# One operand of 512 columns for both halves of v's weights, and one copy out of PSUM for each tile

## The chip, the cores and the metric

The kernel runs on one core of a Trainium2 chip. The metric is the time of one execution in microseconds (us); the time before is the median of three runs.

## The reference

One layer of a diffusion backbone is computed for 1024 latent tokens (8 tiles of 128) and 256 context tokens (2 tiles), of width 1024. What matters here is the input projection, whose columns are split into u, q, k, v, g and the gate's rank columns r:

```
hx = _rmsnorm(x, norm1) * (1 + cx1) + sx1          # the same for the context, hc
ux, qx, kx, vx, gx, lgx = _split_proj(hx @ w_in, w_gk2, b_gk)
logit = einsum('blnr,nrk->nblk', r, w_gk2) + b_gk   # r: 2 x 16 columns of hx @ w_in
lg = log_sigmoid(logit) / 16
... chunked gated linear attention over q, k, v, lg; a pooling mixer over u
... @ w_out, gated residual, RMSNorm, router, top-2 mixture of 16 experts, final RMSNorm
```

v has 512 columns for each token of all ten tiles. Everything is float32.

## The kernel before

Each engine has its own program, written out by hand, and the programs meet at semaphores. An engine works strictly in its own order.

**Products.** For float32 accuracy each operand is split into a high part (fp32r) and a low part (the rest), and a product is three matmuls: high x high, high x low, low x high. `hx` is [hx_h, hx_l], a tile's transposed tokens, 8 pieces k of 128 rows each. The weights w_in are brought in eight parts of 256 columns: parts 0 and 1 are v's halves, 2 and 3 u's, then k, q and two of g. A part is loaded raw, its high part is made by ScalarE (`part_high`, line 889) or, for u's first part (m = 2), by VectorE (`piece_high`, line 1256), and its low part by VectorE (`part_low`, line 1260). The high part of v's half 0 lies in `high`, and u's first high part is written over it; v's half 1 has a place of its own, `high_v1`. The wait ahead of the write is `piece_free`: for m = 2 it is `proj_done` >= `part_end[0]` = 19, that is, products 0 to 18 done.

**Steps.** The products are numbered by `groups`: n = 0 to 19 are v, n = 2t + h for tile t and half h; 20 to 27 are u, then k, q and g. The three engines each run a loop over these steps n and hang other work on them. TensorE's loop (from line 2141) does `proj(n)`, then, where the step has them: `turn_rows` of a later tile (transposes, line 1942; tile 5 after step 6, tile 6 after 8, tile 7 after 10, tile 8 after 12, tile 9 after 14), `late_turn` (line 2115; after steps 8, 13, 17, 20, 22, ...), `rank_rows` (line 2021; after 7, 15, 18), `logits` (line 2093; two tiles each, after 16, 18, 20, 22, 24) and `cumulate` (line 2103; one tile, from step 18 on). `turn_rows(t)` waits until VectorE has scaled row t (line 1233) and until tile t - 1 has been copied out. `logits(pair)` waits for `softplus` of 2 x pair tiles. v's first four tiles also have a lead pass over k = 0 to 3 (`half_highs`, `half_lows`, line 2066) that runs while the modulation weights are still coming; `proj` (line 2047) then does k = 4 to 7. Tiles 4 to 9 are done whole in `proj`, 24 matmuls of 256 columns for a half.

**VectorE's loop** (from line 1434) has a fixed order within a step: outputs of a turned tile (line 1240), rank rows (1337), evacuations, scaling of a row, the low part of a tile (1251), late row (1328), softplus (1349; tile n - 17 at step n), the highs and lows of a weight part, and then pieces ("quarters") of the late modulation sum (`late_sum`, lines 1309 and 1311, the weights of each quarter loaded by DMA when the quarter before the last is done). At step 18 stand softplus 1, the two highs and two lows of u's first part, and quarter 13; at step 19 the rank rows, softplus 2 and quarters 14 and 15; at step 20 softplus 3 and quarters 16 and 17. `late_turn(i)` on TensorE waits for quarter 4i + 3, and quarter 4i + 4 waits for `late_turn(i)`.

**ScalarE** copies v, u and g out of PSUM (`evacuate`, line 934), does the decays' functions (lines 899 to 903) and the highs. For tiles 0 to 3 both halves of a tile share one bank and leave it in one copy; for tiles 4 to 9 each half has a bank, 0 or 1 in turn, and a copy of its own.

Of the kernel before, what the change touches and what calls it, by code (L numbers as in the profile page):

```python
# [23 lines left out]
F32 = mybir.dt.float32  # L24
I32 = mybir.dt.int32
F32R = mybir.dt.float32r
ALU = mybir.AluOpType
ACT = mybir.ActivationFunctionType
AX = mybir.AxisListType

P = 128
D = 1024
KC = D // P
NX = 8
NCT = 2
NT = NX + NCT
# [6 lines left out]
HALF = 512  # L43
# [9 lines left out]
HC = HALF // 2  # L53
QUARTERS = ([-1, 3, 5, 6] + [5 + q for q in range(4, 14)] + [19, 19] + [20 + q // 2 for q in range(16)])
MID = P // 2
NH = 4
# [23 lines left out]
def hybrid_block(nc, x, c, ctx_in, c_ctx, w_mod, b_mod, norm1, norm2, w_in, w_gk2, b_gk, w_pool,  # L80
                 pool_scale, gla_gain, w_out, w_router, router_bias, w1, w3, w2, norm_f, inv_counts, out):
    with ExitStack() as stack:
# [11 lines left out]
        def at(off, pattern=None, n=None, **dims):  # L94
            v = arena[:, off:off + n]
            return v.rearrange(pattern, **dims) if pattern else v
# [4 lines left out]
        PART = KC * HC  # L101
        O_T = PART
        with nc.sbuf_tensor("low_even", [P, PART], F32R) as low_even, nc.sbuf_tensor("hx_h", [P, NT, KC, P], F32R) as hx_h, \
                nc.sbuf_tensor("hx_l", [P, NT, KC, P], F32R) as hx_l, nc.sbuf_tensor("low_odd", [P, PART], F32R) as low_odd, nc.sbuf_tensor("high", [P, PART], F32R) as high_part:
            pass
        hx = [hx_h, hx_l]
        O_L = O_T + NT * D
        O_ODD = O_T + NT * 2 * D
        raw_part = [at(0, None, PART), at(O_ODD, None, PART)]
        low_part = [low_even, low_odd]  # L110
        early_mod = [at(off, "p (k n) -> p k n", UNIT, k=KC) for off in (O_T, O_T + 4 * D, O_L, O_L + 4 * D)]
        with nc.sbuf_tensor("lead_l", [P, O_L], F32), nc.sbuf_tensor("hx_f", [P, NT, KC, P], F32) as hx_f:
# [5 lines left out]
        O_Q = O_F + 4096  # L118
# [4 lines left out]
        vals = at(O_V, "p (t n) -> p t n", NT * HALF, t=NT)  # L123
# [13 lines left out]
            pass  # L137
        with nc.sbuf_tensor("lead_r", [P, O_U + 3456], F32), nc.sbuf_tensor("rank_parts", [P, KC, 2, RANK2], F32R) as w_r2:
            pass
        with nc.sbuf_tensor("lead_v1", [P, O_Q + 4 * HALF], F32), nc.sbuf_tensor("high_v1", [P, PART], F32R) as high_v1:  # L140
            pass
        with nc.sbuf_tensor("lead_q", [P, O_G], F32), nc.sbuf_tensor("high_q", [P, PART], F32R) as high_q:
            pass
        raw_u0 = at(O_U + 256, None, PART)
        high_of = {1: high_v1, 5: high_q}
        sq0 = at(O_U + 256, None, D)
        small_rows = at(O_U + 1280, None, P)[0:85]
# [180 lines left out]

        def bank_of(n):

            if n < 2 * NH:
                return (0, 1, 4, 5)[n // 2]
            return n % 2 if n < RING else n % PB

        def columns_of(n):

            return slice((n % 2) * HC, (n % 2 + 1) * HC) if n < 2 * NH else slice(0, HC)

        def bank_before(n):

            if n < 2 * NH + 2:
                return -2 if n < 2 * NH else 2 * (n % 2) + 1
            return n - 2 if n < RING + 2 else {RING + 2: -1, RING + 3: -1}.get(n, n - PB)

        def rows_of(n):
# [55 lines left out]
        def half_no(t, part):  # L401

            return t + 1 if part == 0 else NH + t + 1
# [9 lines left out]
        for n, g in enumerate(groups):  # L413
            on_act = g[0] in "ugv"
            if on_act:
                na += 0 if n % 2 and n < 2 * NH else 1
                evac[n] = ("ev_a", na)
            else:
                nv += 1
                evac[n] = ("ev_v", nv)  # L420
# [414 lines left out]
        def _(act):  # L835
# [80 lines left out]

            def evacuate(n):
                g = groups[n]
                if evac[n][0] != "ev_a" or (n < 2 * NH and n % 2 == 0):
                    return  # L920
                ev(n)
                if g[0] == "v":
                    out_ap, func = vals[:, g[2], g[1] * HC:(g[1] + 1) * HC], ACT.Copy
                    if n < 2 * NH:
                        out_ap = vals[:, g[2], :]
                elif g[0] == "u":
                    if g[1:] == (2, 0):
                        act.wait_ge(S["lg_done"], NT)
                    out_ap, func = uT[:, g[1], g[2] * HALF:(g[2] + 1) * HALF], ACT.Copy
                else:  # L930
                    if g[1:] == (0, 0):
                        act.wait_ge(S["late_used"], len(QUARTERS))
                    out_ap, func = gate[:, g[2], g[1] * HC:(g[1] + 1) * HC], ACT.Silu
                act.activation(out_ap, ps[:, bank_of(n), 0:HALF if g[0] == "u" or n < 2 * NH else HC], func).then_inc(S["ev_a"], 1)

            def scale_row(t):
                act.wait_ge(S["pow_ready"], t + 1)
# [283 lines left out]
        def _(dve):  # L1221
# [187 lines left out]
            def evacuate(n):  # L1409
                g = groups[n]  # L1410
                if evac[n][0] != "ev_v":
                    return
                dve.wait_ge(S["proj_done"], n + 1)
                if g[0] == "v":
                    dve.tensor_copy(vals[:, g[2], g[1] * HC:(g[1] + 1) * HC], ps[:, bank_of(n), 0:HC]).then_inc(S["ev_v"], 1)
                    return
                a, (t0, m) = g[1], tok_groups[g[2]]
                if g[1:] == (0, 2):
                    dve.wait_ge(S["cum_read"], NT)
                for d in range(2):  # L1420
                    proj_out = ps[:, bank_of(n), 0:m * P].rearrange("p (t i) -> p t i", i=P)
                    if g[0] == "k":
                        kd = kdec[:, t0:t0 + m, d, a, :]
                        ins = dve.tensor_tensor(kd, proj_out, kd, ALU.mult)
                    else:
                        qd = qdec[:, t0:t0 + m, d, a, :]
                        ins = dve.scalar_tensor_tensor(out=qd, in0=proj_out, scalar=DK ** -0.5, in1=qd,  # L1427
                                                       op0=ALU.mult, op1=ALU.mult)
                ins.then_inc(S["ev_v"], 1)
# [495 lines left out]
        def _(pe):  # L1925
# [85 lines left out]
            def rank_rows(n):  # L2011
# [10 lines left out]
                                        hx[part][:, first:first + count, k, :], start=(k == 0 and part == 0), stop=(k == KC - 1 and part == 1))  # L2022
                ins.then_inc(S["r_done"], 1)

            def proj(n):

                g, m = groups[n], part_of[n]
                if bank_before(n) >= 0:
                    s, v = evac[bank_before(n)]
                    pe.wait_ge(S[s], v)  # L2030
                elif n >= NV:
                    pe.wait_ge(S["sp_ready"], NT)
                w = [p_[:, :].rearrange("p (k n) -> p k n", k=KC) for p_ in (high_for(m), low_part[m % 2])]
                if g[0] == "v" and g[1] == 0:
                    pe.wait_ge(S["hx_low"], half_no(g[2], 1))
                if by_rows(m):
                    t, out_ap = g[2], ps[:, bank_of(n), columns_of(n)]
                else:
                    c, (t0, count) = g[1] % 2, tok_groups[g[2]]
                    pe.wait_ge(S["part_split"], 2 * m + c + 1)  # L2040
                    out_ap = ps[:, bank_of(n), 0:count * P]
                for k in range(4 if n < 2 * NH else 0, KC):
                    if by_rows(m) and n == part_first[m] and k % 4 == 0:
                        pe.wait_ge(S["part_split"], split_no(m, k // 4))
                    for i, (x_, w_) in enumerate(((0, 0), (0, 1), (1, 0))):
                        if by_rows(m):
                            ins = pe.matmul(out_ap, hx[x_][:, t, k, :], w[w_][:, k, :],  # L2047
                                            start=(k == 0 and i == 0), stop=(k == KC - 1 and i == 2 and (n % 2 == 1 or n >= 2 * NH)))
                        else:
                            ins = pe.matmul(out_ap, w[w_][:, k, c * P:(c + 1) * P], hx[x_][:, t0:t0 + count, k, :],  # L2050
                                            start=(k == 0 and i == 0), stop=(k == KC - 1 and i == 2))
                    if k == 3 and n + 1 == part_end[m] and m == 6:
                        ins.then_inc(S["half_used"], 1)
                ins.then_inc(S["proj_done"], 1)

            def half_pass(t, h, x_, w_):

                if x_ == 1:
                    pe.wait_ge(S["hx_low"], half_no(t, 0))
                elif h == 0 and w_ == 0:  # L2060
                    pe.wait_ge(S["hx_high"], half_no(t, 0))
                if t == 0 and x_ == 0:
                    pe.wait_ge(S["part_split" if w_ else "part_high"], split_no(h, 0))
                w = (low_part[h] if w_ else high_for(h))[:, :].rearrange("p (k n) -> p k n", k=KC)
                for k in range(4):
                    pe.matmul(ps[:, bank_of(2 * t + h), columns_of(2 * t + h)], hx[x_][:, t, k, :], w[:, k, :],  # L2066
                              start=(h == 0 and k == 0 and x_ == 0 and w_ == 0), stop=False)

            def half_highs(t):

                for h in range(2):
                    half_pass(t, h, 0, 0)
                    half_pass(t, h, 0, 1)
                    if t == 0:
                        half_pass(t, h, 1, 0)

            def half_lows(t):

                for h in range(2):
                    half_pass(t, h, 1, 0)  # L2080

            def logits(pair):
                if pair == 0:
# [401 lines left out]
```

## Time and profile before

| | us |
|---|---|
| median of 3 runs | 901.26 (900.67 to 901.73) |
| span of the profiled execution, first to last instruction | 899.0 |
| TensorE busy | 867.7 (97%) |
| VectorE busy | 637.7 (71%) |
| ScalarE busy | 409.8 (46%) |
| GpSimd busy | 186.8 (21%) |
| DMA, mean | 217 GB/s |

Only the span is recorded of the profiled execution; the median of the runs lies 2.3 us above it. In a timeline a row gives the start and the duration of an instruction (or of several alike, xN); the brackets hold how long its engine was idle before it and what ended that. Matmuls overlap in time, so their pace is read from start to start. PE is TensorE, DVE VectorE, ACT ScalarE, POOL GpSimd.

### The profile page before, as it was taken

What the parts mean: (1) busy time and instruction counts of PE and PEld (TensorE: products, weight loads), DVE (VectorE), ACT (ScalarE), POOL (GpSimd) and SP (SyncE); (2) the same over time, 40 slices, a digit from 0 to 9 for tenths busy, and PEclk for the clock granted to TensorE, in tenths of its full rate; (3) what the DMA queues carried; (4) which work ended last, traced back from release to release, by engine and by line L of the source; (5) the groups of instructions that cost most, each with busy time, mean ns of one, the idle gap of its engine ahead of it and who ended that gap; (6) DMA issues with size and microseconds to landing.
All of it is one profiled execution on the core that took longest, in us unless ns stands there. A gap on an engine that the chain in (4) does not pass through costs nothing.

```text
span 899.0 us, 15366 instructions
## 1 busy us (share of the span) xinstructions
PE 867.7 (97%) x5532; PEld 737.1 (82%) x5533; DVE 637.7 (71%) x907; ACT 409.8 (46%) x574; POOL 186.8 (21%) x225
## 2 busy tenths in 40 slices
PE   8999999999999999999799999999999999999993
PEld 6789878888996667887688888988898888888882
DVE  1678755699767657567885578499846647599995
ACT  3584456111225422222524265476634525477782
POOL 4042001100000010110042233133313222234333
PEclk9999999999999999999979999999999999999997
DMA  9954566511035123123957969799989587599994
GB/s 342 340 176 125 172 194 196 156 47 48 1 141 188 47 95 117 72 94 125 387 198 227 324 183 359 216 333 377 376 258 314 178 243 239 183 342 376 373 365 160
DMA packets 81844, 195.27 MB, mean 217 GB/s; under 512 B 4407, under 2 KB 12812, under 8 KB 81802
## 3 DMA queue, kind: packets, MB, share of 16 engines
q1 hardware_dynamic: 70656, 158.87, 49.7%
q0 software_dynamic: 8272, 25.84, 11.5%
q10 hardware_dynamic: 2874, 10.01, 2.8%
q8 instruction: 27, 0.44, 0.2%
q14 instruction: 15, 0.12, 0.0%
HBM read 169.57 MB, written 25.71 MB: 217 GB/s over the span
## 4 chain that ended last, share of the span: by engine, by line
PE 84%; DVE 11%; issue 2%; POOL 1%; ACT 1%; DMA 1%; ACTq 0%; POOLq 0%; DVEq 0%
PE ps L2386 28%; PE ps L2047 9%; PE ps L2397 9%; PE ps L2050 7%; PE ps L2402 4%; PE ps L2380 2%; PE ps L2247 2%; PE ps L2238 1%; PE ps L2239 1%; PE ps L2240 1%; DVE arena L1380 1%; PE ps L2189 1%; PE ps L2103 1%; PE ps L2021 1%; PE ps L2066 1%
## 5 line engine op out<-in xcount | busy, mean ns | idle before, releaser
L2386 PE MATMUL ps<-w3h,xTh 128*128 128x256 f32 x368 | 105.9, 288 | 0.0
L2386 PE MATMUL ps<-w3h,xTl 128*128 128x256 f32 x368 | 104.1, 283 | 0.0
L2386 PE MATMUL ps<-w3l,xTh 128*128 128x256 f32 x368 | 104.1, 283 | 0.0
L1112 ACT ACTIVATE w1h<-raw 128x2048 fp32r (+1 forms) x32 | 61.1, 1912 | 60.5 <-PE ps L2402 40.3
L1811 DVE TENSOR_TENSOR w1l<-raw,w1h 128x2048 fp32r<-128x2048 f32 x30 | 68.6, 2286 | 26.9 <-ACT w1h L1112 26.9
L2386 PE MATMUL ps<-w2h,hTh 128*128 128x512 f32 x184 | 77.1, 419 | 0.5
L1112 ACT ACTIVATE w2h<-raw 128x2048 fp32r (+1 forms) x32 | 61.3, 1917 | 28.3 <-PE ps L2386 25.2
L1811 DVE TENSOR_TENSOR w3l<-raw,w3h 128x2048 fp32r<-128x2048 f32 x32 | 73.1, 2287 | 0.0
L745 POOL DMA_INDIRECT x_rows<-arena,block_dst x21 | 49.9, 2374 | 109.2 <-DVE arena L1829 109.2
L2397 PE MATMUL ps<-w1h,xTh 128*128 128x512 f32 x184 | 72.4, 393 | 0.0
L2386 PE MATMUL ps<-w2l,hTh 128*128 128x512 f32 x184 | 72.2, 392 | 0.0
L2386 PE MATMUL ps<-w2h,hTl 128*128 128x512 f32 x184 | 72.2, 392 | 0.0
L2397 PE MATMUL ps<-w1l,xTh 128*128 128x512 f32 x184 | 72.1, 392 | 0.0
L1112 ACT ACTIVATE w3h<-raw 128x2048 fp32r (+1 forms) x32 | 61.2, 1917 | 23.3 <-PE ps L2386 22.0
L1811 DVE TENSOR_TENSOR w2l<-raw,w2h 128x2048 fp32r<-128x2048 f32 x32 | 71.7, 2283 | 0.0
L2386 PEld LDWEIGHTS ps<-w3l,xTh 128*128 128x128 f32 x368 | 70.5, 192 | 0.9
L2386 PEld LDWEIGHTS ps<-w3h,xTh 128*128 128x128 f32 x368 | 70.4, 191 | 0.9
L2386 PEld LDWEIGHTS ps<-w3h,xTl 128*128 128x128 f32 x368 | 70.5, 191 | 0.0
L730 POOL COPY block_tok<-slot_tok 128x1 int32 (+1 forms) x22 | 25.3, 1152 | 154.7 <-PE ps L2380 154.7
L2047 PE MATMUL ps<-high,hx_h 128*128 128x256 f32 x192 | 55.5, 289 | 0.4 <-DVE arena L1427 0.4
L2047 PE MATMUL ps<-high,hx_l 128*128 128x256 f32 x192 | 54.2, 282 | 0.0
L2402 PE MATMUL ps<-w1h,xTl 128*128 128x512 f32 x184 | 49.2, 389 | 0.0
(411 smaller groups left out, 2147.7 us busy)
## 6 DMA issues: line engine op xcount, KB each, us to landing
raw<-in_w_dram SPq DMA_DIRECT2D x48, 2048.0 KB, 12.3
arena<-in_w_mod_dram SPq DMA_DIRECT2D x32, 512.0 KB, 4.0
arena<-in_x_dram SPq DMA_DIRECT2D x16, 512.0 KB, 9.5
arena<-in_w_mod_dram SPq DMA_DIRECT2D x3, 2048.0 KB, 13.9
arena<-in_w_in_dram SPq DMA_DIRECT2D x6, 1024.0 KB, 6.8
x_rows<-arena ACTq DMA_DIRECT2D x9, 512.0 KB, 2.9
hx_rows<-arena ACTq DMA_DIRECT2D x9, 512.0 KB, 4.4
wo_f<-in_w_out_dram SPq DMA_DIRECT2D x2, 2048.0 KB, 8.6
```

What stands on the lines that cost most here:

```text
L730: pool.tensor_copy(block_tok[:, :], slot_tok[:, bass.ds(b, 1)]).then_inc(S["tok_ready"], 1)
L745: pool.indirect_dma_start(out=x_dram, out_offset=bass.IndirectOffsetOnAxis(ap=block_dst[:, s:s + 1], axis=0), in_=ysb[:, 0, :], in_offset= ...
L1112: act.activation(half_of(j, w_hi[j][:, :], k), half_of(j, raw[:, bass.ds(base, UNIT)], k), ACT.Copy).then_inc(w_high[j], 1)
L1380: link(dve, sc, dve.tensor_tensor(dst[:, lo:lo + n, :], src[:, lo:lo + n, :], src[:, lo + L // 2:lo + L // 2 + n, :], ALU.add))
L1811: dve.tensor_tensor(half_of(j, w_lo[j][:, :], k), half_of(j, raw[:, bass.ds(base, UNIT)], k), half_of(j, w_hi[j][:, :], k).bitcast(F32), A ...
L2047: ins = pe.matmul(out_ap, hx[x_][:, t, k, :], w[w_][:, k, :], start=(k == 0 and i == 0), stop=(k == KC - 1 and i == 2 and (n % 2 == 1 or n ...
L2050: ins = pe.matmul(out_ap, w[w_][:, k, c * P:(c + 1) * P], hx[x_][:, t0:t0 + count, k, :], start=(k == 0 and i == 0), stop=(k == KC - 1 and ...
L2247: ins = pe.matmul(ps[:, 5 + h, :], g_f[:, t, (k - NG) * P:(k - NG + 1) * P], out_w[h][:, k, :], start=False, stop=(k == KC - 1))
L2380: ins = pe.transpose(ps[:, k // 4, (k % 4) * P:(k % 4 + 1) * P], xg[:, k * P:(k + 1) * P], ident[:, :])
L2386: ins = pe.matmul(out_ap, parts[l][:, lhs], w_parts[w][:, cols], start=start and n == 0, stop=stop and n == 2)
L2397: pe.matmul(ps[:, 2, :], xTh[:, k * P:(k + 1) * P], w[:, k * HALF:(k + 1) * HALF], start=(k == 0 and w is w1h), stop=False)
L2402: ins = pe.matmul(ps[:, 2, :], xTl[:, k * P:(k + 1) * P], w1h[:, k * HALF:(k + 1) * HALF], start=False, stop=(k == KC - 1))
```

## The change

The high parts of v's two halves become one tensor `high_both` with two slots, at the same addresses as `high` and `high_v1` before, and `v_high` is a view of it with both halves' 256 columns for a piece k. From tile 1 on, a high part of v is multiplied as one operand of 512 columns: `half_highs` and `half_lows` do so in the lead passes of tiles 1 to 3, and a new function `both_halves(t)` does the rest of tiles 1 to 9, for each k one matmul high x high of 512 columns, two of high x low with 256 columns, and one low x high of 512 columns. Tile 0 stays as it is. `both_halves(t)` runs at step 2t + 1; at the even steps 2, 4, ... 18 `proj` returns with nothing done. It counts `proj_done` up by 2 at its end. Each tile of v now has one whole bank (`bank_of`, `columns_of`, `bank_before`), and ScalarE copies it out at once, 512 columns wide, after the odd step. The other lines of the diff name the same places of memory by tensors of their own.

```diff
--- before.py
+++ after.py
@@ -101,12 +101,16 @@
         PART = KC * HC
         O_T = PART
         with nc.sbuf_tensor("low_even", [P, PART], F32R) as low_even, nc.sbuf_tensor("hx_h", [P, NT, KC, P], F32R) as hx_h, \
-                nc.sbuf_tensor("hx_l", [P, NT, KC, P], F32R) as hx_l, nc.sbuf_tensor("low_odd", [P, PART], F32R) as low_odd, nc.sbuf_tensor("high", [P, PART], F32R) as high_part:
+                nc.sbuf_tensor("hx_l", [P, NT, KC, P], F32R) as hx_l, nc.sbuf_tensor("low_odd", [P, PART], F32R) as low_odd, nc.sbuf_tensor("high_columns", [P, PART], F32):
             pass
         hx = [hx_h, hx_l]
         O_L = O_T + NT * D
         O_ODD = O_T + NT * 2 * D
-        raw_part = [at(0, None, PART), at(O_ODD, None, PART)]
+        with nc.sbuf_tensor("raw_even", [P, PART], F32) as raw_even:
+            pass
+        with nc.sbuf_tensor("raw_lead", [P, O_ODD], F32), nc.sbuf_tensor("raw_odd", [P, PART], F32) as raw_odd:
+            pass
+        raw_part = [raw_even[:, :], raw_odd[:, :]]
         low_part = [low_even, low_odd]
         early_mod = [at(off, "p (k n) -> p k n", UNIT, k=KC) for off in (O_T, O_T + 4 * D, O_L, O_L + 4 * D)]
         with nc.sbuf_tensor("lead_l", [P, O_L], F32), nc.sbuf_tensor("hx_f", [P, NT, KC, P], F32) as hx_f:
@@ -137,11 +141,15 @@
             pass
         with nc.sbuf_tensor("lead_r", [P, O_U + 3456], F32), nc.sbuf_tensor("rank_parts", [P, KC, 2, RANK2], F32R) as w_r2:
             pass
-        with nc.sbuf_tensor("lead_v1", [P, O_Q + 4 * HALF], F32), nc.sbuf_tensor("high_v1", [P, PART], F32R) as high_v1:
-            pass
         with nc.sbuf_tensor("lead_q", [P, O_G], F32), nc.sbuf_tensor("high_q", [P, PART], F32R) as high_q:
             pass
-        raw_u0 = at(O_U + 256, None, PART)
+        with nc.sbuf_tensor("high_lead", [P, O_ODD + PART], F32), nc.sbuf_tensor("high_both", [P, 2, O_Q + 4 * HALF - O_ODD - PART], F32R) as high_both:
+            pass
+        high_part, high_v1 = high_both[:, 0, 0:PART], high_both[:, 1, 0:PART]
+        v_high = high_both[:, :, 0:PART].rearrange("p h (k n) -> p h k n", k=KC)
+        with nc.sbuf_tensor("raw_lead_u", [P, O_U + 256], F32), nc.sbuf_tensor("raw_u", [P, PART], F32) as raw_u:
+            pass
+        raw_u0 = raw_u[:, :]
         high_of = {1: high_v1, 5: high_q}
         sq0 = at(O_U + 256, None, D)
         small_rows = at(O_U + 1280, None, P)[0:85]
@@ -328,18 +336,21 @@
 
         def bank_of(n):
 
-            if n < 2 * NH:
-                return (0, 1, 4, 5)[n // 2]
+            if n < NV:
+                return (0, 1, 4, 5, 0, 1)[n // 2] if n < 2 * NH + 4 else n // 2 % 2
             return n % 2 if n < RING else n % PB
 
         def columns_of(n):
 
-            return slice((n % 2) * HC, (n % 2 + 1) * HC) if n < 2 * NH else slice(0, HC)
+            return slice((n % 2) * HC, (n % 2 + 1) * HC) if n < NV else slice(0, HC)
 
         def bank_before(n):
 
-            if n < 2 * NH + 2:
-                return -2 if n < 2 * NH else 2 * (n % 2) + 1
+            if n < NV:
+                t = n // 2
+                return -2 if t < NH else 2 * (t - NH if t < NH + 2 else t - 2)
+            if n < NV + 2:
+                return NV - 4 + 2 * (n - NV)
             return n - 2 if n < RING + 2 else {RING + 2: -1, RING + 3: -1}.get(n, n - PB)
 
         def rows_of(n):
@@ -413,7 +424,7 @@
         for n, g in enumerate(groups):
             on_act = g[0] in "ugv"
             if on_act:
-                na += 0 if n % 2 and n < 2 * NH else 1
+                na += 0 if n % 2 and n < NV else 1
                 evac[n] = ("ev_a", na)
             else:
                 nv += 1
@@ -916,13 +927,11 @@
 
             def evacuate(n):
                 g = groups[n]
-                if evac[n][0] != "ev_a" or (n < 2 * NH and n % 2 == 0):
+                if evac[n][0] != "ev_a" or (n < NV and n % 2 == 0):
                     return
                 ev(n)
                 if g[0] == "v":
-                    out_ap, func = vals[:, g[2], g[1] * HC:(g[1] + 1) * HC], ACT.Copy
-                    if n < 2 * NH:
-                        out_ap = vals[:, g[2], :]
+                    out_ap, func = vals[:, g[2], :], ACT.Copy
                 elif g[0] == "u":
                     if g[1:] == (2, 0):
                         act.wait_ge(S["lg_done"], NT)
@@ -931,7 +940,7 @@
                     if g[1:] == (0, 0):
                         act.wait_ge(S["late_used"], len(QUARTERS))
                     out_ap, func = gate[:, g[2], g[1] * HC:(g[1] + 1) * HC], ACT.Silu
-                act.activation(out_ap, ps[:, bank_of(n), 0:HALF if g[0] == "u" or n < 2 * NH else HC], func).then_inc(S["ev_a"], 1)
+                act.activation(out_ap, ps[:, bank_of(n), 0:HALF if g[0] in "uv" else HC], func).then_inc(S["ev_a"], 1)
 
             def scale_row(t):
                 act.wait_ge(S["pow_ready"], t + 1)
@@ -1411,9 +1420,6 @@
                 if evac[n][0] != "ev_v":
                     return
                 dve.wait_ge(S["proj_done"], n + 1)
-                if g[0] == "v":
-                    dve.tensor_copy(vals[:, g[2], g[1] * HC:(g[1] + 1) * HC], ps[:, bank_of(n), 0:HC]).then_inc(S["ev_v"], 1)
-                    return
                 a, (t0, m) = g[1], tok_groups[g[2]]
                 if g[1:] == (0, 2):
                     dve.wait_ge(S["cum_read"], NT)
@@ -2022,8 +2028,27 @@
                                         hx[part][:, first:first + count, k, :], start=(k == 0 and part == 0), stop=(k == KC - 1 and part == 1))
                 ins.then_inc(S["r_done"], 1)
 
+            def both_halves(t):
+
+                n = 2 * t
+                if bank_before(n) >= 0:
+                    s, v = evac[bank_before(n)]
+                    pe.wait_ge(S[s], v)
+                pe.wait_ge(S["hx_low"], half_no(t, 1))
+                for k in range(4 if t < NH else 0, KC):
+                    pe.matmul(ps[:, bank_of(n), :], hx[0][:, t, k, :], v_high[:, :, k, :], start=(k == 0), stop=False)
+                    for h in range(2):
+                        low = low_part[h][:, :].rearrange("p (k n) -> p k n", k=KC)
+                        pe.matmul(ps[:, bank_of(n), columns_of(2 * t + h)], hx[0][:, t, k, :], low[:, k, :], start=False, stop=False)
+                    ins = pe.matmul(ps[:, bank_of(n), :], hx[1][:, t, k, :], v_high[:, :, k, :], start=False, stop=(k == KC - 1))
+                ins.then_inc(S["proj_done"], 2)
+
             def proj(n):
 
+                if 2 <= n < NV:
+                    if n % 2:
+                        both_halves(n // 2)
+                    return
                 g, m = groups[n], part_of[n]
                 if bank_before(n) >= 0:
                     s, v = evac[bank_before(n)]
@@ -2068,16 +2093,23 @@
 
             def half_highs(t):
 
+                if t > 0:
+                    pe.wait_ge(S["hx_high"], half_no(t, 0))
+                    for k in range(4):
+                        pe.matmul(ps[:, bank_of(2 * t), :], hx[0][:, t, k, :], v_high[:, :, k, :], start=(k == 0), stop=False)
+                    for h in range(2):
+                        half_pass(t, h, 0, 1)
+                    return
                 for h in range(2):
                     half_pass(t, h, 0, 0)
                     half_pass(t, h, 0, 1)
-                    if t == 0:
-                        half_pass(t, h, 1, 0)
+                    half_pass(t, h, 1, 0)
 
             def half_lows(t):
 
-                for h in range(2):
-                    half_pass(t, h, 1, 0)
+                pe.wait_ge(S["hx_low"], half_no(t, 0))
+                for k in range(4):
+                    pe.matmul(ps[:, bank_of(2 * t), :], hx[1][:, t, k, :], v_high[:, :, k, :], start=False, stop=False)
 
             def logits(pair):
                 if pair == 0:
```

## Rows read from the trace of the kernel before

**Rows 1.** The page: busy us (share of the span) xinstructions of each engine.

```profile
PE 867.7 (97%) x5532; PEld 737.1 (82%) x5533; DVE 637.7 (71%) x907; ACT 409.8 (46%) x574; POOL 186.8 (21%) x225
```

**Rows 2.** Stretches of the span: us, busy us (count) by engine, PEclk, DMA, GB/s.

```profile
51.69:173.80 122.11, 122.11 (x827) 104.17 (x829) 86.25 (x139) 64.53 (x174) 19.76 (x33) 1.00 0.56 171
173.80:226.90 53.10, 52.76 (x273) 44.83 (x272) 48.86 (x72) 6.38 (x8) 2.13 (x3) 1.00 0.15 45
```

**Rows 3.** TensorE's waits from 40 to 230 us: us in total, times, longest.

```profile
PE ps L1942 <- issue: 0.5, 1, 0.5
PE ps L2047 <- DVE arena L1427: 0.4, 1, 0.4
```

**Rows 4.** TensorE's timeline in tile 2's lead pass: start, us, instruction.

```profile
33.76 0.64 PE L2066 MATMUL ps<-low_even,hx_h 128*128 128x256 f32 x4
...
35.20 0.28 PE L1992 MATMUL ps<-sel,arena 128*128 128x2 f32 x2
```

**Rows 5.** TensorE's timeline, u's first product (step 20) and what follows.

```profile
112.08 0.40 PE L2050 MATMUL ps<-hx_l,high 128*128 128x512 f32 x1
...
114.38 0.39 PE L2050 MATMUL ps<-hx_h,high 128*128 128x512 f32 x1
...
116.88 0.39 PE L2050 MATMUL ps<-hx_l,high 128*128 128x512 f32 x1
...
117.55 1.13 PE L2093 MATMUL ps<-arena 33*128 33x512 f32 x4
```

**Rows 6.** ScalarE's timeline, a copy of 512 columns of u.

```profile
120.54 0.58 ACT L934 ACTIVATE arena<-ps 128x512 f32<-128x512 f32 x1
```

**Rows 7.** VectorE's timeline, rows of tiles 5 and 6 scaled.

```profile
55.21 0.75 DVE L1233 TENSOR_SCALAR arena<-arena,stat 128x1024 f32<-128x1024 f32 x1
...
63.05 0.75 DVE L1233 TENSOR_SCALAR arena<-arena,stat 128x1024 f32<-128x1024 f32 x1
```

**Rows 8.** TensorE's timeline, turn of tile 5 and the places after it.

```profile
56.08 1.04 PE L1942 MATMUL ps<-ident,arena 128*128 128x128 f32 x8
...
62.23 0.27 PE L2047 MATMUL ps<-high,hx_h 128*128 128x256 f32 x1
...
100.54 0.43 PE L2115 MATMUL ps<-wp,ones 128*32 128x128 f32 x8
...
103.87 1.08 PE L2021 MATMUL ps<-hx_h,rank_parts 128*64 128x256 f32 x8
...
105.79 1.13 PE L2093 MATMUL ps<-arena 33*128 33x512 f32 x4
...
110.71 1.06 PE L2103 MATMUL ps<-tri,arena 128*128 128x129 f32 x8
...
111.53 0.48 PE L2050 MATMUL ps<-hx_h,high 128*128 128x512 f32 x1
```

**Rows 9.** VectorE's timeline from softplus 1 to softplus 3.

```profile
102.85 0.68 DVE L1349 SCALAR_TENSOR_TENSOR arena<-ps,arena 128x512 f32<-128x512 f32 x1
104.15 0.82 DVE L1256 CAST high<-arena 128x1024 fp32r<-128x1024 f32 x1 [0.61 <-PE ps L2047]
105.00 1.23 DVE L1260 TENSOR_TENSOR low_even<-arena,high 128x1024 fp32r<-128x1024 f32 x1
...
115.06 0.69 DVE L1349 SCALAR_TENSOR_TENSOR arena<-ps,arena 128x512 f32<-128x512 f32 x1 [0.25 <-DVE wp L1311]
```

**Rows 10.** VectorE's timeline after product 21: a low part.

```profile
126.43 1.23 DVE L1260 TENSOR_TENSOR low_odd<-arena,high 128x1024 fp32r<-128x1024 f32 x1 [3.25 <-ACT high L889]
```

**Rows 11.** The late-weight loads (line 526) to landing.

```profile
DMA to landing us min/median/max: 3.6/4.0/6.9
```

**Rows 12.** Stretches by TensorE alone: busy us (count), PEclk, DMA, GB/s.

```profile
442.00:446.00 4.00, 2.07 (x19) 1.00 1.03 407
...
448.00:458.00 10.00, 10.00 (x49) 0.50 0.50 172
...
460.00:462.00 2.00, 2.00 (x8) 0.73 0.70 199
```

## The prediction

> **What bounds the kernel now.** I read the page first: TensorE is busy for 97% of the span of 899.0 us, VectorE for 71% [rows 1]. A table by stretches then shows that TensorE has no idle time at all from 51.69 to 173.80 us, the stretch that holds the end of v's products and most of u's and k's, at the full granted clock, with 0.34 us idle in the 53.1 us behind it [rows 2]. Its waits from 40 to 230 us are two, of 0.5 and 0.4 us [rows 3]. So what shortens or lengthens TensorE's program up to 227 us moves the end by as much, as long as nobody else is late. The waits of TensorE do not say how near the others are to being late, so I read the timelines of VectorE and TensorE side by side at each place where the change alters their order.
>
> **What the matmuls save.** A pair of 256-column matmuls becomes one of 512. Busy times (0.28 and 0.39 us) overlap, so I count from start to start. In the lead pass of tile 2, twelve 256-column matmuls take from 33.76 to 35.20 us, 120 ns each [rows 4]. In u's first product the 512-column ones go from 112.08 to 116.88 in 21 steps, 228.6 ns each [rows 5]. A pair costs 240 ns, its replacement 228.6: 11.4 ns less. Pairs: tiles 1 to 3 have 4 + 4 in the lead passes and 8 in the second half, 48 together; tiles 4 to 9 have 16 each, 96. 144 x 11.4 ns = 1.65 us. Bounds: nothing, if v's two halves lying far apart cost what the joining saves; 1.9 us, with the 226.7 ns at which the last eleven steps of that product run. I take 1.7. The Trainium skill ("TensorE: Matmul & The Clock Gate", Back-to-back issue gap) gives N/2.4 + 2.5 ns at the full clock, by which a pair saves only 2.5 ns and all of them 0.4 us; our rows show a larger fixed part, and the sum goes by them.
>
> **The evacuations.** For tiles 4 to 9 two ScalarE copies of 256 columns become one of 512, which takes 0.58 us where u has it. The bank is wanted two tiles later, with 32 or more matmuls of the tile between standing ahead of it, so they hide the copy. I put this at nothing [rows 6]; with that cover gone it would be up to 0.6 us for a tile.
>
> **The order changes too.** A tile's products now all stand at the odd step 2t + 1; at the even step nothing is left. Work hung on an even step (turns of later tiles, the rank product of step 18, logits) therefore comes a half tile earlier, or the half tile later. The first such place is the turn of tile 5 after step 6. It needs tile 5's row scaled by VectorE, which ends at 55.21 + 0.75 = 55.96 us; the turn began at 56.08 [rows 7, 8]. VectorE is in its own order there (a piece of the late sum, tile 4's output, the scaling) and gets nothing sooner. The turn stays put, but 12 matmuls (1.44 us) that ran ahead of it now run behind it: 1.45 us lost. The turn of tile 6 needs a row done at 63.05 + 0.75 = 63.80. TensorE is there, with the rank product, at 62.23 + 1.44 - 0.1 = 63.6, where before it still had 24 matmuls to do: 0.3 us [rows 7, 8]. Each later tile gives 16 x 11.4 ns = 0.2 us back, and VectorE has the rows of tiles 7 to 9 done about when TensorE comes for them or before, tile 9's with no margin: nothing, or 0.3 us at most.
>
> The third place is step 18. VectorE does quarter 12 only after TensorE's late turn (100.54), then a row, then softplus 1, done at 102.85 + 0.68 = 103.53 [rows 9]. The second pair of logits needs this. Before, 24 matmuls and the rank product (up to 105.79) lay between the late turn and those logits; now only the rank product, 1.92 us (103.87 to 105.79), does [rows 8]. From the start of the late turn to the end of softplus 1 it is 103.53 - 100.54 = 3.0 us, the late turn takes up to 0.43 and the rank product 1.92, 2.35 together: 0.65 us of waiting, 0.7 with the passage from VectorE. Together the v stage ends by -1.7 + 1.45 + 0.3 + 0.7 = +0.8 us, at 110.71 + 0.8 = 111.5 instead of 110.71.
>
> **The large term.** u's first weights are split by VectorE into the place of v's high part. The wait is for 19 products done, that is, for product 18. Today this comes while TensorE still has product 19 to run: VectorE starts the piece at 104.15, 0.28 us after TensorE's next work began at 103.87 and 7.4 us before u's first product at 111.53 [rows 8, 9]. After the change both counts of tile 9 come together at its end. So VectorE stands until 111.5 + 0.28 + 0.1 (the last matmul is longer, 0.39 against 0.28 us). Behind that wait VectorE has, in its order: two highs and two lows, quarter 13, the rank rows, softplus 2, quarters 14 and 15, softplus 3, which ended at 115.06 + 0.69 = 115.75. This is 115.75 - 104.15 = 11.6 us of almost unbroken work [rows 9]; TensorE's third pair of logits at step 20 wants softplus 3. Before, these logits began at 117.55 with 1.8 us to spare [rows 5]. Now they begin 0.38 + 11.6 + 0.05 = 12.0 us after the end of v, where it was 117.55 - 110.71 = 6.84: 5.2 us more. All 5.2 of it is idle on TensorE, in two stretches. The first low is done at 105.00 + 1.23, 2.1 us after VectorE's start, and TensorE has only the cumulation (110.71 to 111.53) ahead of u [rows 8, 9]: it idles 0.38 + 2.1 - 0.8 = 1.7 us there. The other 3.5 us lie behind product 20, in two parts with the small late turn between.
>
> **Is it given back?** Only where TensorE idles and the idling ends by something that does not move. Up to 227 only 0.4 us of idle time is left on TensorE [rows 2, 3], and this follows VectorE, which at 126.43 has itself been waiting, for ScalarE's high of weights whose place TensorE's product 21 had to free [rows 10]. The loads of the late weights are issued on VectorE's count and move with it. The expert weights are loaded behind y, so they move as well. I count nothing given back. The sum is +0.8 + 5.2 = +6.0 us on the profiled span of 899.0. The median of the runs, 901.26, lies 2.3 us above the span; I add the 6.0 to it: **907.3 us**. A difference of less than 0.2% (1.8 us) can't be told from none here.
>
> **Bounds.** If no turn stalls in the v stage, the end of v moves by -1.7 and the sum is +3.5. Upward: VectorE's next quarters use weights whose loads are issued when it has done the quarter before the last. A load takes 3.6 to 6.9 us to land, 4.0 in the median [rows 11]; one that is slow where VectorE is late adds up to 6.9 - 4.0 = 2.9: +8.9.
>
> **Rivals.**
> *The clock falls.* In the trace the clock was 1.00 up to 446 us, with only 19 small matmuls from 442 to 446; it was 0.50 (1.2 GHz) from 448 to 458 and still 0.73 from 460 to 462 [rows 12]. The new stretch behind product 20 has nearly 4 us with 8 small matmuls in it, which resembles this. If some 4 us of products then run at half clock, as the rows allow, this costs 2 us: +8, 909.3. Against it: TensorE was dense right up to it. The Trainium skill (same page, HAM oscillation) says likewise that waits between bursts bring the half clock back.
> *Not slower.* The wait costs nothing if softplus 3 isn't on TensorE's way: then the sum is +0.8, 902.1, and without stalls at the turns -1.7, 899.6. It decides when what stands behind the piece on VectorE takes under 6.8 us rather than 11.6. The order in the code and the rows speak against it. Only if the widened matmuls save 2 us or more as well does it become faster; no row shows such a pace.
> *Only the u weights are late.* If VectorE's work behind the split were taken up in the same time in which TensorE runs product 20, only the wait for the first low stays: 0.8 + 1.7 = +2.5, 903.8.
>
> **Chances.** The forecast with its bounds (+3.5 to +8.9) 0.68; the clock 0.14; not slower 0.12 (of it 0.04 faster); only the weights late 0.06. The likeliest's own range is 904.8 to 910.2. The range that is to hold the time 8 times in 10 leaves out the not-slower case and a little above: 903.4 to 910.3. Slower 0.87, within 0.2% 0.09, faster 0.04.
>
> **What would show it.** In the new trace: 144 fewer matmuls, v's at 120 and 228 ns from start to start; TensorE idle ahead of tile 5's turn by about 1.5 us and before the second logits by 0.7; VectorE's cast of u's first piece at about 111.9 instead of 104.15; TensorE idle ahead of u's first product by 1.7 us, and ahead of the late turn and the logits by 3 to 4 us; the logits at 123.5 instead of 117.55, and u, k, q and g later by an even 6 us. The prediction is wrong if VectorE has the softplus done before product 20 ends, or if the shift at 123 us is gone by 280.

## The result and the profile after

The change makes the kernel slower: 910.31 us in the median of 6 runs (909.17 to 911.07), against 901.5 (900.59 to 905.29) for the kernel before in the same sessions. The two medians lie 8.8 us apart; the ratio on record for the runs is 1.0083, with a 95% interval of 1.0062 to 1.0105. The profiled span is 907.6 us, 8.6 more than before. The forecast was 907.3 us, +6.0; of the 2.6 us beyond it in the span, 2.4 are the rival of the falling clock, which came true on top.

The page of the changed kernel, the row that answers to [rows 1]: busy us (share of the span) and instructions by engine.

```profile
PE 872.7 (96%) x5388; PEld 732.5 (81%) x5389; DVE 637.7 (70%) x907; ACT 409.8 (45%) x568; POOL 188.0 (21%) x225
```

TensorE has 144 matmuls fewer and ScalarE 6 copies fewer, as they should. But TensorE is busy for 5.0 us more, and it waits too. Its waits from 40 to 240 us, where [rows 3] had two short ones:

```profile
PE ps L2147 <- DVEq L1325: 2.9, 1, 2.9
PE ps L1948 <- DVE arena L1242: 1.5, 2, 1.3
PE ps L2075 <- DVE low_even L1269: 1.3, 1, 1.3
PE ps L2125 <- DVE arena L1358: 1.0, 2, 0.7
PE ps L1948 <- issue: 0.5, 1, 0.5
PE ps L2072 <- DVE arena L1433: 0.4, 1, 0.4
```

The first four are new, 6.7 us: the late turn behind u's first product (line 2147), the turns of tiles 5 and 6 (1948), u's first product (2075) and the second and third pairs of logits (2125). TensorE's timeline at these places; a bracket says how long it idled before the row and for whom:

```profile
55.53 0.98 PE L1948 MATMUL ps<-ident,arena 128*128 128x128 f32 x7 [1.27 <-DVE arena L1242]
...
63.37 1.09 PE L1948 MATMUL ps<-ident,arena 128*128 128x128 f32 x8 [0.27 <-DVE arena L1242]
...
100.91 0.43 PE L2147 MATMUL ps<-wp,ones 128*32 128x128 f32 x8
...
104.03 0.70 PE L2125 MATMUL ps<-arena 33*128 33x512 f32 x2 [0.72 <-DVE arena L1358]
...
111.67 1.05 PE L2135 MATMUL ps<-tri,arena 128*128 128x129 f32 x8
114.04 0.47 PE L2075 MATMUL ps<-hx_h,high_both 128*128 128x512 f32 x1 [1.32 <-DVE low_even L1269]
...
122.67 0.65 PE L2147 MATMUL ps<-wp,ones 128*32 128x128 f32 x8 [2.94 <-DVEq L1325]
123.55 2.08 PE L2125 MATMUL ps<-arena 33*128 33x512 f32 x4 [0.23 <-DVE arena L1358]
125.55 2.09 PE L2135 MATMUL ps<-tri,arena 128*128 128x129 f32 x8
```

Against [rows 8] and [rows 5]: v ends at 111.67 instead of 110.71, u begins at 114.04 instead of 111.53, the third pair of logits at 123.55 instead of 117.55. Each of these shifts is in truth some 0.35 us larger, for the two profiles differ by that before any altered work runs. v's first matmul starts at 22.93 us in this one and at 23.28 in the one before.

The last rows of TensorE's timeline show one thing more: the logits take 2.08 us for what took 1.13. The cause stands in the stretches of TensorE alone (busy us, count, granted clock, DMA share, GB/s):

```profile
115.00:120.00 5.00, 4.72 (x21) 1.00 0.31 91
120.00:122.00 2.00, 0.00 (x0) 0.96 0.25 57
122.00:124.00 2.00, 1.11 (x10) 0.50 0.80 252
124.00:126.00 2.00, 2.00 (x6) 0.50 0.75 187
126.00:128.00 2.00, 2.00 (x10) 0.50 1.05 364
128.00:130.00 2.00, 2.00 (x9) 0.83 1.08 381
```

The clock falls to 0.50 (1.2 GHz) within the 2.94 us of idle time, shortly before 122, and is back between 128 and 130. The Trainium skill ("TensorE: Matmul & The Clock Gate", HAM oscillation) tells of such a case, where waits between bursts of matmuls bring the half clock back. The trace agrees: 0.50 behind this wait.

VectorE's side, which answers to [rows 9]:

```profile
103.21 0.68 DVE L1358 SCALAR_TENSOR_TENSOR arena<-ps,arena 128x512 f32<-128x512 f32 x1
111.94 0.69 DVE L1265 CAST high_both<-raw_u 128x1024 fp32r<-128x1024 f32 x1 [8.06 <-PE ps L2043]
112.67 1.22 DVE L1269 TENSOR_TENSOR low_even<-raw_u,high_both 128x1024 fp32r<-128x1024 f32 x1
...
122.71 0.69 DVE L1358 SCALAR_TENSOR_TENSOR arena<-ps,arena 128x512 f32<-128x512 f32 x1 [0.25 <-DVE wp L1320]
```

VectorE does nothing for 8.06 us and then has its whole list ahead of it: 11.5 us from the cast to the end of softplus 3. From there all is later by an even amount. TensorE's first product of a turned k with v (the first one of the state's loop) is a good mark; before it stood at 241.96:

```profile
250.38 1.09 PE L2221 MATMUL ps<-arena,ktok 128*64 128x128 f32 x16
```

That is +8.4 there, and the experts' first product comes at 467.60 instead of 459.05, +8.55 (+8.8 and +8.9 when both are counted from v's first matmul). Nothing is given back.

### The profile page after: what moved, and what is told of

It reads as the page before. It is cut to its first block, busy times and chain, and to the rows that moved or that the text cites. A ratio compares the mean times of both kernels' runs of the same rounds, so it can differ in the third digit from the quotient of the medians.

```text
span 907.6 us, 15072 instructions
## 1 busy us (share of the span) xinstructions
PE 872.7 (96%) x5388; PEld 732.5 (81%) x5389; DVE 637.7 (70%) x907; ACT 409.8 (45%) x568; POOL 188.0 (21%) x225
## 4 chain that ended last, share of the span: by engine, by line
PE 80%; DVE 12%; ACT 2%; issue 2%; POOL 1%; DMA 1%; ACTq 0%; POOLq 0%; DVEq 0%
PE ps L2418 28%; PE ps L2429 9%; PE ps L2075 6%; PE ps L2434 4%; PE ps L2072 4%; PE ps L2412 2%; PE ps L2279 2%; PE ps L2270 1%; PE ps L2271 1%; PE ps L2272 1%; PE ps L2039 1%; PE ps L2043 1%; PE ps L2042 1%; DVE arena L1389 1%; PE ps L2221 1%
## 5 line engine op out<-in xcount | busy, mean ns | idle before, releaser
L1320 DVE SCALAR_TENSOR_TENSOR wp<-arena,silu_c,wp 128x512 f32<-128x512 f32 x56 | 42.0, 750 | 9.9 <-DMA arena<-in_w_mod_dram 7.8
L1830 DVE TENSOR_TENSOR hTl<-ps,hTh 128x256 fp32r<-128x256 f32 x46 | 19.4, 422 | 38.3 <-ACT hTh L1141 38.3
```

The costliest lines, as they stand in the source:

```text
L1320: ins = dve.scalar_tensor_tensor(out=macc, in0=w, scalar=silu_c[:, k:k + 1], in1=macc, op0=ALU.mult, op1=ALU.add)
L1830: dve.tensor_tensor(hTl[:, cols], ps[:, 5, cols], hTh[:, cols].bitcast(F32), ALU.subtract)\
```

## The experiments

The executions of one kernel differ by some us: the kernel before ran in 899.9 to 906.5 us over the 29 runs of the last session, and the profiled executions differ in waits of the expert stage. So beside the ratio of the runs each table row has start times from the profile: v's first matmul, the third logits and the mark. v's first matmul starts at 22.90 to 23.28 us, and this has nothing to do with the edits: it is 23.28 in the kernel before and 22.95 in the same kernel with one late wait. So the column "mark, later" is counted from v's first matmul, and compared with the kernel before.

| kernel | v's first | third logits | mark | mark, later | ratio of the runs (95%) |
|---|---|---|---|---|---|
| before | 23.28 | 117.55 | 241.96 | | |
| the change | 22.93 | 123.55 | 250.38 | 8.8 | 1.0083 (1.0062 to 1.0105) |
| tile 9 in halves | 23.23 | 118.20 | 242.61 | 0.7 | 1.0012 (0.9987 to 1.0037) |
| idle time filled | 23.10 | 123.68 | 248.08 | 6.3 | 1.0071 (1.0043 to 1.0098) |
| order only | 22.95 | 124.69 | 250.67 | 9.0 | 1.0099 (1.0062 to 1.0136) |
| before, late wait | 22.95 | 122.25 | 249.89 | 8.3 | 1.0093 (1.0060 to 1.0126) |
| even steps, tile 9 in halves | 23.24 | 117.55 | 241.99 | 0.1 | 1.0005 (0.9983 to 1.0027) |
| the same, not joined | 22.90 | 118.61 | 243.02 | 1.4 | 1.0024 (0.9999 to 1.0049) |
| even steps, tile 9 joined | 23.07 | 120.23 | 244.62 | 2.9 | 1.0067 (1.0039 to 1.0094) |

From the third logits to the mark it is 124.4 us in the kernel before and in every other kernel whose clock stays up behind them. In the three where the clock falls it is 126.8 (the change), 126.0 (order only) and 127.6 (before, late wait): the half clock costs 2.4, 1.6 and 3.2 us.

**Is it the late split of u's weights? Tile 9 in halves.**

```diff
-                if 2 <= n < NV:
+                if 2 <= n < NV - 2:
                     if n % 2:
                         both_halves(n // 2)
```

with `start` and `stop` of the 256-column matmuls set for a bank that two products share.

> The change, but tile 9 alone is done in its two halves again (products 18 and 19 of 24 matmuls of 256 columns, one bank, one copy), so that product 18 is counted before product 19 runs. Theory (the late split of u's first weights is the large term): VectorE's cast for u's first piece comes at about 104.5 us instead of 111.94, no idle time ahead of u and of the third pair of logits, the clock stays up, the 0.7 us ahead of the second pair of logits is gone too; left are the 1.3 and 0.3 us ahead of the turns of tiles 5 and 6 and a saving of 1.5 us. Span about 899.4, within 0.2% of the kernel before. Rival (the loss comes from the 512-column matmuls or from the early part of the v stage): the span stays at 905 or more.

VectorE's cast and TensorE's late turn:

```profile
104.83 0.82 DVE L1265 CAST high_both<-raw_u 128x1024 fp32r<-128x1024 f32 x1 [0.62 <-PE ps L2072]
```

```profile
117.84 0.43 PE L2147 MATMUL ps<-wp,ones 128*32 128x128 f32 x8
118.20 1.13 PE L2125 MATMUL ps<-arena 33*128 33x512 f32 x4
```

The cast is back, both idle stretches around u are gone, and with them 8.1 of the 8.8 us at the mark. The runs can't be told from before. The rival falls: the joined matmuls of tiles 1 to 8 are all in this kernel. The span of the profile is 904.5, not 899.4 as expected, but at the mark it is only 0.7 behind; most of the rest arises in the expert stage, in a wait of 2.9 us that the profile of before has not, and in 2.4 us at a place where that one has 1.6. They touch no line of the change, and the runs (900.62 to 907.96) spread much as those of before do. What this kernel does not separate is the count from the joining of tile 9, for both went back; the next one does.

**Is it the late split alone? The kernel before with that wait.**

```diff
-                return S["proj_done"], part_end[m - 2]
+                return S["proj_done"], part_end[m - 2] + (1 if m == 2 else 0)
```

> The kernel before with one thing altered: the split of u's first weights waits for 20 products instead of 19. It prices the large term alone, in the old order and with the old matmuls. Theory: VectorE's cast comes at 111.0 instead of 104.15, TensorE idles 1.7 us ahead of u and some 3.5 behind its first product, the third logits start at 122.6 instead of 117.55 (+5.1), and if the clock falls in the idle stretch as it did in the change another 2.4: span 904.1 or 906.5. Rival (VectorE's work behind the split has slack): no more than +1.7, span 900.7.

TensorE's waits in it:

```profile
PE ps L2115 <- DVEq L1316: 2.9, 1, 2.9
PE ps L2050 <- DVE low_even L1260: 1.3, 1, 1.3
PE ps L1942 <- issue: 0.5, 1, 0.5
PE ps L2093 <- DVE arena L1349: 0.5, 1, 0.5
```

One number in a wait gives +5.0 at the third logits (counted from v's first matmul) and, with the clock at half from about 122 to 129 us, +8.3 at the mark, nearly the whole loss. Not one matmul is altered in it. From the end of v to the third logits it is 11.86 us here and 11.88 in the change, against 6.84 before.

**Is the rest the clock? The idle time filled.**

```diff
+                if n == NV:
+                    pe.wait_ge(S[evac[bank_before(n + 1)][0]], evac[bank_before(n + 1)][1])
+                    for _ in range(12):
+                        pe.matmul(ps[:, bank_of(n + 1), 0:P], ones[:, :], ones[:, :], start=True, stop=True)
```

> The change, with 12 throw-away matmuls of 128 columns behind u's first product, where TensorE idles 2.9 us ahead of the late turn. No other engine's work or wait is altered. Theory (2.4 us of the loss is the half clock from about 121 to 129 us, on top of the +6.0 that the idle times make): the clock stays at 1.00, the third logits still start at about 123.5, what follows is 2.4 us earlier, span about 905.2. Rival (the clock is not what the last 2.4 us come from; they are late loads of quarter 17 or a slower VectorE): span 907.6 as for the change.

TensorE's timeline, and its stretch with the clock:

```profile
119.74 2.84 PE L2184 MATMUL ps<-ones 128*128 128x128 f32 x24
122.80 0.43 PE L2147 MATMUL ps<-wp,ones 128*32 128x128 f32 x8 [0.21 <-DVEq L1325]
123.68 1.13 PE L2125 MATMUL ps<-arena 33*128 33x512 f32 x4 [0.45 <-DVE arena L1358]
```

```profile
120.00:130.00 10.00, 9.34 (x63) 1.00 0.78 244
```

(The 12 matmuls are plain float32 and appear as x24.) The logits start at the same time as in the change (123.68 against 123.55), the clock stays at 1.00, the logits take 1.13 us again, and from the logits to the mark it is 124.40 us instead of 126.83. So 2.4 us of the loss are the half clock, and 6.3 are the waits of the new order less what the joining saves. The runs alone do not separate the two kernels: the medians are 907.91 and 910.31, from different sessions, and the intervals of the ratios overlap.

**What do the joined matmuls save? The order only,** with each joined matmul written as two of 256 columns:

```diff
-                    pe.matmul(ps[:, bank_of(n), :], hx[0][:, t, k, :], v_high[:, :, k, :], start=(k == 0), stop=False)
                     for h in range(2):
                         ...
+                        pe.matmul(..., hx[0][:, t, k, :], v_high[:, h, k, :], start=(k == 0 and h == 0), stop=False)
```

and likewise for hx[1] and in the lead passes.

> The change's order of the work, banks, counts and copies, but every high part of v is multiplied in two matmuls of 256 columns as before the change. It prices the joining alone. Theory (a pair saves 11 ns, 1.6 us in all): v's last tile ends about 1.5 us later than in the change, all else alike, span 909.1. Rival (the joined operand costs as much as it saves, or the change's loss is in it): span 907.6 or less.

v ends, with the start of the cumulation, at 112.83 us instead of 111.67. From tile 6's turn (63.51 and 63.37) to the end of v this kernel takes 1.02 us longer for 96 pairs, with the same 0.7 us of waiting on the way in both: 10.6 ns a pair. The pairs ahead of that turn bring less, as the turns of tiles 5 and 6 wait for VectorE in both kernels. From v's first matmul to the end of v it is 1.14 us in all, so the theory's price of a pair holds and its sum of 1.5 us was a third too big. The formula of the Trainium skill ("TensorE: Matmul & The Clock Gate", Back-to-back issue gap), given there for a matmul by itself, makes it 2.5 ns a pair, an estimate of 0.24 us for the 96. The measured 1.02 us decides against it. At the mark this kernel is only 0.3 us behind the change, since the clock fell later in its profiled execution (at about 126) and cost 0.9 us less.

**Does it become faster with an order that has no waits? Even steps,** with `start` and `stop` as in "tile 9 in halves"; the second kernel has each joined matmul as two besides, as in "order only".

```diff
-                if 2 <= n < NV:
-                    if n % 2:
+                if 2 <= n < NV - 2:
+                    if n % 2 == 0:
                         both_halves(n // 2)
```

> The joined matmuls for tiles 1 to 8, but a tile's products all stand at its even step 2t instead of the odd one, and tile 9 is done in halves. Work hung on a step so comes later against the tiles, never earlier. Theory (every loss of the change is its order, none the matmuls): no idle time ahead of the turns of tiles 5 and 6 and none around u; perhaps 0.6 us ahead of the late turn behind tile 6, which waits for quarter 7. The saving of 1.5 us is kept but for that: the third logits at about 116.4 us against 117.55, median ratio 0.9987 (0.9980 to 1.000). Rival (a tile turned later has its high and low parts late, so TensorE waits ahead of a tile): the third logits at 117.5 or later, ratio 1.000 or more.

> The same order as the kernel with even steps and tile 9 in halves, but with all high parts in two matmuls of 256 columns. With no waits in the v stage it prices the joining alone. Theory (11 ns a pair, 128 pairs): v's last product ends 1.5 us later than in that kernel, the third logits too. Rival (the joining is worth 2.5 ns a pair as the page's formula has it): 0.3 us later.

TensorE's waits in the first of the two:

```profile
PE ps L2147 <- DVEq L1325: 0.9, 1, 0.9
PE ps L1948 <- issue: 0.5, 1, 0.5
PE ps L2072 <- DVE arena L1433: 0.4, 1, 0.4
```

The waits at the turns are gone, but the late turn behind tile 6 waits 0.9 us for quarter 7. u's first product starts at 111.40 instead of 111.53, so the saving is nearly used up by then; and VectorE, a little behind, has softplus 3 done at 117.40, which puts the third logits at 117.55 as before. My theory of a gain of 1 us was wrong in this, and the rival's mark (117.5 or later) was met, though no tile's parts came late: what TensorE saves it waits for at VectorE's quarter 7 and, for a moment, at softplus 3. Against the twin without joining two stretches without a wait in either kernel show the price of a pair. From tile 6's turn to tile 8's it is 13.48 us joined and 13.80 not; from the late turn behind it (83.08 and 83.65) to u's first product (111.40 and 112.28) it is 28.32 and 28.63. That is 0.3 us for 32 pairs each time, 10 ns a pair, as the theory had it and not the 2.5 of the rival. In all the twin is 1.4 us behind at the mark, of which 0.6 are its longer waits (1.2 against 0.9 for quarter 7, 0.3 for softplus 3). The other 0.8 are less than 10 ns for each of the 128 pairs: from v's first matmul to tile 6's turn, 64 pairs bring only 0.28 us.

**And with tile 9 joined as well:** the same with `2 <= n < NV`.

> The change with its tiles at the even step, tile 9 joined too. The split of u's first weights still waits for all of tile 9, but the rank product, the second logits and two cumulations now stand behind tile 9 and cover VectorE's work. Theory: tile 9 ends at about 105.5, VectorE's cast comes at 105.9, the second cumulation waits some 2 us for ScalarE's read of the first, u's first product starts near 112.3, the third logits near 118.4 (+0.8 on before), and the clock stays up: ratio 1.001. Rival (any late count for u's weights costs TensorE what VectorE loses): the third logits at 120 or later.

```profile
PE ps L2135 <- ACT dec L925: 2.4, 1, 2.4
PE ps L2147 <- DVEq L1325: 1.5, 1, 1.5
PE ps L1948 <- issue: 0.5, 1, 0.5
PE ps L2072 <- DVE arena L1433: 0.4, 1, 0.4
```

The mechanism is as expected (the cast comes with tile 9's end, at 107.11, its wait is covered, the second cumulation waits for ScalarE), the sizes are not: tile 9 ends 1.3 us later than I had it, and the third logits come at 120.23 instead of 118.4. By its own mark, 120 or later, the rival came true; but not by its mechanism, as TensorE waits here neither for `low_even` nor for softplus 3. Its waits are 2.4 us for ScalarE and 1.5 us for quarter 7. The clock stayed at 1.00 from 100 to 240 us. The runs are slower (1.0067) than the 2.9 us at the mark make it. The profiled execution (904.08 us) was one of the three shortest of ten; in three of the four longest (909.07, 912.78, 912.90) the mean granted clock was 0.977 or 0.978, against 0.982 to 0.986 in the others. So the clock may have fallen somewhere in those; no trace of them shows where.

## Why the prediction was right, and where it was off

- *The matmuls save 1.7 us.* Their pace is as taken from [rows 4] and [rows 5], and a pair saves 10 to 11 ns. But the change ends v only 1.14 us ahead of the kernel with the order alone; the term was too big by some 0.5. (The upper bound was also read a little high: from 114.38 to 116.88 eleven steps take 227.3 ns each, not 226.7, which makes it 1.8 us and not 1.9.)
- *The evacuations cost nothing.* No matmul waits for a copy in the profile after. Right.
- *The turns of tiles 5 and 6 wait 1.45 and 0.3 us.* 1.27 and 0.27. Tile 9's turn had no wait, as said.
- *The second logits wait 0.7 us.* 0.72.
- *v ends 0.8 us later.* Counted from v's first matmul it is 1.3 us. That the start at 111.67 came next to the forecast 111.5 is luck: this profile runs 0.35 us ahead of the one before. The three waits less the 1.14 us make 1.1; the other 0.2 stand in no wait, and their source stays open.
- *The late split.* The cast was forecast 0.38 us after the end of v and came 0.27 after it; from it to the end of softplus 3 it took 11.5 us (11.6). From the end of v to the third logits it is 11.88 us instead of 6.84, +5.0 (5.2). The idle time ahead of u was 1.32 (1.7): only 0.27 and 1.95 were needed where 0.38 and 2.1 were counted, and the cumulation covers 1.05 us (its duration) rather than 0.8 (its pace). That tile 9 in halves takes nearly all of the loss away, and the old kernel with the late wait has nearly all of it, shows this term to be the cause.
- *Nothing given back.* Right: from the third logits to the mark it is 124.4 us before and in the change with its idle time filled.
- *The clock.* Here the likeliest case failed: it took the clock to stay up, with 0.14 for the rival. It fell in the changed kernel and in both experiments that idle 2.9 us there (order only, and before with the late wait), and it costs 2.4 us in the change, where the rival was priced at 2. I had the stretch right (nearly 4 us with 8 small matmuls) and let "TensorE was dense right up to it" weigh against it. In all three kernels TensorE was busy without a break from u's first product to that stretch, 5.7 us in the change, and the clock fell all the same. The sum is +1.3 + 5.0 + 2.4 = +8.8, which is the mark's, in place of +0.8 + 5.2 = +6.0.

The range, 903.4 to 910.3, ends where the measured median lies (910.31). That it reaches so far is partly luck: its top was reckoned from a slow load of the late weights, which did not come, and what filled the room was the clock, a case of its own in the prediction.

## What to carry to other kernels

When products are joined, the point in time at which an operand's buffer is counted free moves to the end of the joined product: look for who waits for that count, and what stands behind the wait in that engine's list. The price is not the late operand itself (1.3 us here) but the list behind it: 11.5 us of VectorE's work, which had 13.4 us of TensorE's to hide behind (104.15 to 117.55) and now has only what follows the end of v, 6.8 us. Set against it, the wider matmuls of this kernel save 10 to 11 ns a pair. And the half clock belongs in the forecast: all three profiles here in which TensorE idled 2.9 us at this place had it, at a cost of 1.6 to 3.2 us.

## What was not expected of the hardware

With the clock at 0.50 the logits' two matmuls took 2.08 us instead of 1.13, and it came back between 128 and 130 us, the matmuls having begun again at 122.67. Where it fell varied between kernels with the same idle stretch of 2.9 us: within it in the change, about 1 us behind the late turn in the kernel before with the late wait (the stretch from 122 to 124 has 0.58), and only at about 126 us in the kernel with the order alone, 2 us behind its late turn at 123.81, when TensorE was busy again. Its stretches by TensorE alone:

```profile
122.00:125.00 3.00, 0.73 (x10) 1.00 0.60 171
125.00:128.00 3.00, 3.00 (x14) 0.71 0.82 236
128.00:131.00 3.00, 3.00 (x11) 0.72 1.07 375
```

What sets this moment stays open.
